# Hybrid decoder trunk on 8 cores: 96 dummy matmuls ahead of TensorE's program, other load gates, and another place in the order for the sample lane

## What was changed

It has four parts. Ahead of its list PE runs 96 matmuls of the constant tile ONES with itself (128x128 by 128x128) into bank 7, which nothing reads; they wait for nothing but ONES. `GATES` holds the first three weight loads back until row 0 of lane 0 (instead of row 1) has landed, and the others until row 0 of lane 1 (instead of row 3). The sample lane's rows are issued at loads 160 + c instead of 40 + c. And the numbers that set the order are others: `SLAG` 50 for 60; the stretch in which the sample lane goes ahead begins at layer 1's mixer (`bv`) and no longer at layer 1's `dn`; within it the rank is `EARLY_RANK`, 2 as before; the planner counts 0.10 us for an `rst` piece (4 matmuls of one column) instead of 0.26.

```diff
-SLAG = 60
+SLAG = 50
-EARLY = (("dn", 1), ("up", 2))
+EARLY_RANK = 2
+NWARM = 96
+EARLY = (("bv", 1), ("up", 2))
-GATES = ((0, 1, 0), (3, 3, 1))
+GATES = ((0, 0, 0), (3, 0, 1))
...
             if t == 2:
-                lands = 40 + c
+                lands = 160 + c
...
-            rst.append(self.add("rst", (pi, t, c), "pe", 0.26, lag=0.26 + PE_LAG, after=[q], behind=rst[-1:], rank=0,
+            rst.append(self.add("rst", (pi, t, c), "pe", 0.10, lag=0.10 + PE_LAG, after=[q], behind=rst[-1:], rank=0,
...
-            return 2 if p.pos < last_pos - SLAG or self.early[0] <= p.pos < self.early[1] else 5
+            if self.early[0] <= p.pos < self.early[1]:
+                return EARLY_RANK
+            return 2 if p.pos < last_pos - SLAG else 5
...
+            w.wait_ge("const", 1)
+            for _ in range(NWARM):
+                e.matmul(PS[:, NBANK - 1, 0:128], lhsT=ONES[:, :], rhs=ONES[:, :], start=True, stop=True)
             for p in O.order["pe"]:
```

## The program it belongs to

```python
def trunk(x, conv_prev, pool_prev, ffn_prev, start_pos, ...):
    for i in range(DEPTH):
        kind, j = i % N_MIXERS, i // N_MIXERS
        h = rmsnorm(x, g_mix[i])
        if kind == 0:      # bg, cg, v = split(h @ w_in, 3); (bg * conv3(cg * v)) @ w_out
            y, st = short_conv_mixer(h, conv_prev[j], a_w_in[j], a_conv[j], a_w_out[j])
        elif kind == 1:    # u, v = split(h @ w_in, 2); mixes rmsnorm(v) inside chunks of 128 tokens
            y, v = chunk_mlp_mixer(h, b_w_in[j], b_g_v[j], b_w_s[j], b_bias[j], b_w_out[j])
        else:              # causal means over 2, 4, 8, 16 tokens, then a matmul per group
            y, st = pool_mixer(h, pool_prev[j], start_pos, c_w_group[j], c_scale[j])
        x = x + y
        h = rmsnorm(x, g_ffn[i])
        # g, a = split(h @ w_up, 2); (silu(conv3(g) + b) * a) @ w_down
        y, st = conv_ffn(h, ffn_prev[i], f_w_up[i], f_conv[i], f_conv_b[i], f_w_down[i])
        x = x + y
    return rmsnorm(x, g_final), ...
```

## Where the time went without the edit

| | |
|---|---|
| median of 3 runs | 2701.35 us (2700.0 to 2702.66) |
| profiled execution, time | 2701.96 us |
| its span on the slowest core (core 5) | 2700.3 us |
| spans of the eight cores | 2692.4 to 2700.3 us |
| PE busy, core 5 | 2661.1 us of 2700.3 |
| DVE, ACT, POOL busy | 1631.4, 1272.3, 390.3 us |

### Its profile

One profiled execution on the slowest core, in us unless ns is written; L12 is line 12 of the kernel. 1 busy time (PEld: TensorE's weight loads), 2 busy tenths in 40 slices (PEclk: granted clock), 3 DMA queues, 4 the chain that ended last, 5 costly groups with the idle time before them and its releaser, 6 DMA issues.

```text
span 2700.3 us, 46390 instructions; the slowest of 8 cores (2692.4 to 2700.3 us)
## 1 busy us (share of the span) xinstructions
PE 2661.1 (99%) x14858; PEld 1307.4 (48%) x14858; DVE 1631.4 (60%) x2757; ACT 1272.3 (47%) x3183; POOL 390.3 (14%) x750
## 2 busy tenths in 40 slices
PE   7999999999999999999999999999999999999998
PEld 3444444444544444444455555555564455555555
DVE  6666356653775456655767644776559654567644
ACT  3365224653564224643346632456447653246642
POOL 3111111111011111112011111111120111111110
PEclk9999999999999999999999999999999999999999
DMA  9645445545355555556544444444462344443443
GB/s 186 98 71 74 72 70 83 78 73 74 54 85 74 76 79 74 83 75 111 140 59 76 69 65 77 90 67 71 66 106 53 54 65 78 68 71 63 75 66 99
DMA packets 118651, 214.07 MB, mean 79 GB/s; under 512 B 13200, under 2 KB 31888, under 8 KB 118416
## 3 DMA queue, kind: packets, MB, share of 16 engines
q0 software_dynamic: 104256, 185.64, 46.6%
q1 hardware_dynamic: 14160, 25.46, 2.8%
HBM read 384.36 MB, written 12.29 MB: 147 GB/s over the span
## 4 chain that ended last, share of the span: by engine, by line
PE 95%; DVE 2%; DMA 2%; issue 1%; ACT 0%; SPq 0%; POOL 0%; DVEq 0%; ACTq 0%; POOLq 0%
PE PS L853 61%; PE PS L864 30%; PE PS L879 2%; DMA WR<-wstream 1%; DMA X<-xT 1%; DVE H L1145 1%; PE PS L935 1%; PE PS L922 0%; PE PS L888 0%; PE PS L870 0%; PE PS L872 0%; DMA X<-xsT 0%; DVE T L1174 0%; DVE X L1220 0%; SPq L1393 0%
## 5 line engine op out<-in xcount | busy, mean ns | idle before, releaser
L853 PE MATMUL PS<-H,WR 128*128 128x512 bf16 (+1 forms) x9280 | 1767.5, 348 | 9.0 <-DVE H L1145 3.9
L853 PEld LDWEIGHTS PS<-H,WR 128*128 128x128 bf16 x9280 | 833.2, 98 | 893.8 <-issue 22.4
L864 PE MATMUL PS<-IN,WR 128*128 128x512 bf16 (+1 forms) x4448 | 866.4, 347 | 0.2 <-issue 0.2
L1323 POOL DMA_DIRECT2D WR<-wstream x724 | 382.9, 534 | 2232.6 <-PE PS L853 1457.9
L864 PEld LDWEIGHTS PS<-IN,WR 128*128 128x128 bf16 x4448 | 395.5, 98 | 405.1 <-issue 0.4
L1252 DVE SCALAR_TENSOR_TENSOR T<-G,PV,T 128x512 f32<-128x512 f32 (+1 forms) x520 | 346.6, 670 | 393.3 <-ACT T L1012 346.9
L1009 ACT COPY G<-PS 128x512 f32<-128x512 f32 (+1 forms) x440 | 231.0, 525 | 359.8 <-PE PS L853 357.7
L1256 DVE SCALAR_TENSOR_TENSOR T<-G,PV,T 128x512 f32<-128x512 f32 (+1 forms) x520 | 342.9, 668 | 27.6 <-DVE T L1252 0.9
L1017 ACT ACTIVATE T<-T 128x512 f32<-128x512 f32 (+1 forms) x440 | 243.2, 565 | 227.3 <-DVE T L1256 221.4
L1272 DVE TENSOR_TENSOR IN<-PS,T 128x512 bf16<-128x512 f32 (+1 forms) x440 | 263.5, 608 | 113.0 <-ACT T L1017 81.9
L980 ACT ACTIVATE SQ<-X 128x512 f32<-128x512 f32 (+2 forms) x266 | 148.4, 564 | 379.6 <-DVE X L1226 331.3
(11 more groups left out here) (98 smaller groups left out, 782.0 us busy)
## 6 DMA issues: line engine op xcount, KB each, us to landing
WR<-wstream POOLq DMA_DIRECT2D x596, 256.0 KB, 4.3
WR<-wstream POOLq DMA_DIRECT2D x128, 224.0 KB, 3.7
yT<-X SPq DMA_DIRECT2D x32, 256.0 KB, 6.3
X<-xT SPq DMA_DIRECT2D x16, 256.0 KB, 8.4
IN<-xT SPq DMA_DIRECT2D x16, 256.0 KB, 7.6
STFS<-st_f SPq DMA_DIRECT2D x4, 352.0 KB, 5.0
o_fs<-STFS SPq DMA_DIRECT2D x4, 352.0 KB, 2.5
U<-st_p SPq DMA_DIRECT2D x1, 960.0 KB, 4.8
```

What stands on the lines that cost most here:

```text
L853: ins = e.matmul(bank_of(p, n), lhsT=wv[:, k, :], rhs=H[:, k, t0:t0 + n], start=k == 0, stop=k == KC - 1)
L864: ins = e.matmul(bank_of(d["first"], n), lhsT=wv[:, k - d["lo"], :], rhs=inner(d["pi"], d["i"], conv, t, k), start=k == 0, stop=k == d["nk ...
L1323: e.dma_start(out=WR[:, lo:lo + a].rearrange("p (a b) -> p a b", a=2), in_=wstream[src:src + 128 * a].rearrange("(p a b) -> p a b", p=128, ...
```

## A guess before measuring

PE, busy 99% on core 5, was taken as the bound, losing time to waits and cold clock at four places. Terms summed to -10.1 on core 5, -7.3 on core 6 (2690.4); +1.7 -0.6 gave 2691.5 us, range 2687.0 to 2698.0.

## Timing with the edit

The kernel needs nearly the same time, 0.31% less.

The changed kernel takes 2692.91 us (median of 8 runs), the kernel before 2702.28 us (median of 8 runs beside them). The ratio is 0.9969, 95% interval [0.9958, 0.998]: 0.3% faster. The forecast was 2691.5 us. The kernel before, run again beside the experiments on three chips, had 2702.9, 2701.8 and 2702.0, so a difference of less than 1 us between two experiments says nothing.

The account below looks back on a forecast made before the run.

Parts of the forecast that it names:

- The dummies, 0: Start of the kernel: the 96 dummy matmuls cost nothing and save nothing; taken as 0, bounds 0 and -0.9 us.
- The gates, +1.5: Start: the second gate's earlier load burst shares DMA with lane 1's rows; +1.5 us, bounds -0.6 and +4.5.
- the two rates for the rows' queue: Start: lane 1's rows beside the load burst move 0.06 MB a us (+4.5 us) or 0.11 (-0.6 us).
- the dear end: Rival, 12%: at the start, lane 1's rows move at 0.06 MB a us, costing +4.5 us; total 2694.5 us.
- The sample lane's rows, -5.1 and -3.6: Sample lane's first `stat`, around 130 us: wait and cold clock vanish; -5.1 us on core 5, -3.6 on core 6.
- The bank wait at 727 us and the norm behind it, -0.7 and -1.8: Layer 2, pass 0: the 1.36 us bank wait shrinks, -0.7 us; one more group fills the norm at 747 us, -1.8.
- The norm of pass 1, -5.0 on core 5 and -3.7 on core 6: Near 2090 us: one more wide group and a moved `tap1` cut the 3.67 us wait to 1.3; clock stays up.
- The sample run in the mixer, +1.0: Layer 1's mixer, pass 1: 8 short group pairs in a row make PE wait for DVE; +1.0 us, bounds 0 and 3.
- The stall did not move: Rival, 12%: the last `xsT` row is as late at the sample `stat`'s new place; costs 5.1 us, total 2696.6.
- no start starved: Rival, 5%: the burst of 23 loads starves lane 1's rows at the start; total 2708.2 us.
- the bank wait did not stay: Rival, 10%: the bank wait at 727 us stays and the sample run in the mixer costs 3 us; total 2694.2.
- all waits go: Rival, 8%: all waits go and the start saves, -1.0 and -2.1 us; total 2688.4 us.

## Looking back

### Why the prediction was right, and which of its steps were not

The forecast of 2691.5 us was 1.4 under the median, and its case, the likeliest, is the one that came. The mechanism held at each place that it named, but part of the nearness is luck. The sum ended on core 6 with 2690.4 us, and the slowest core took 2690.5; that was core 3, which gained only 5.8 us since it waits 1.74 us for input rows. The prediction has no term for this place, though core 5 had waited 1.30 us there before. On the two cores that it worked out, core 6 gained 7.6 us where 7.3 were said, and core 5 11.5 where 10.1 were: the start cost less than said, and the input rows gave 0.9. (The sum for core 5 prints -4.8 for the norm of pass 1; its -10.1 comes out with the -5.0 worked out above it.) The steps, one by one:

- **The dummies, 0:** right, for the reason given. The start is paced by rows, `nrm` and weights, and even a clock that is up at the first `stat`, as with 170 dummies, is down again (0.50 from 18 to 22 us) behind the wait for `nrm`.
- **The gates, +1.5:** the term was mis-sized; +0.1 was measured, inside the scatter of the start. The bounds of -0.6 and +4.5 held. Of the two rates for the rows' queue, the one near 0.06 MB a us was wrong here: from 21 to 23 us it moved 0.31 and 0.17 MB, against 0.30 and 0.23 before. The reason is not one of the two rates, but that the burst, issued at 20.13 us and not at 19.1, had no packet run before 22 us. Lane 1's rows were in time, and PE's waits for weights near 30 us are gone. The row of 12 to 14 us that made the dear end, 141 packets against 73, doesn't come again in the changed kernel:

```profile
q0 software_dynamic: 105, 0.19, 67.9%
q1 hardware_dynamic: 107, 0.19, 40.5%
```

The Trainium skill ("DMA: Bandwidth & Descriptors", section on queues, rings and completion order) says that a DMA engine takes turns, packet by packet, between the queues that it has work for. The 105 against 107 agree with it; the 24 against 97 from 22 to 23 us are no test of it, for the burst's packets only begin there (6 in the first half of that us, 18 in the second). By that rule this part would have given -0.6.
- **The sample lane's rows, -5.1 and -3.6:** right; by themselves they gave 4.4 us in the median and 5.6 of lost time at the place. The waiting part came with every stall seen, the part at 1.2 GHz is chance: with only the order changed, the same stall lost 2.9 us on average and not 5.6.
- **The bank wait at 727 us and the norm behind it, -0.7 and -1.8:** 1.36 us became 0.55 and the norm keeps 0.33; -2.1 in all where -2.5 was said.
- **The norm of pass 1, -5.0 on core 5 and -3.7 on core 6:** the mechanism is right, one wide group more behind the `stat` and a clock that stays up. The wait fell from 3.67 to 1.85 us and not to 1.3: the group covers its 1.73, and the `tap1` that moved behind brings nearly nothing. That is -4.5 on core 5 and -3.3 on average over the four cores. That the clock stays up was an assumption, and it held on every core of the changed kernel whose record is complete; of 45 such records of kernels with this order 4 lost it, at 1.8 us each.
- **The sample run in the mixer, +1.0:** +1.3 in the mixer, 0.5 of it given back behind it. On most cores it is +0.9, in waits for DVE as forecast (0.19 and 0.49 us on core 5); the rest is the new wait for weights, which the prediction did not name.
- **The rivals.** The stall did not move, no start starved, the bank wait did not stay. Nor did all waits go, the one rival that would have been faster: 1.85 us are left at the norm, and the start saved nothing.

One thing the prediction did not say is what the experiments brought out: it summed the order's places as if each were a gain of its own. They hang together. Put back any one of the three numbers, and 4 to 6 us of the 9 are lost; the rst number alone gives nothing.

### What to carry to other kernels

Where an order is planned by numbers, don't judge them one at a time: compare whole sets, and read place by place what each did. Before you spend an experiment on the start, see how far two executions of one kernel differ there: a difference read from one core of each, like my 1.2 us, may be theirs and not the change's. And a load that nothing waits for yet, here the sample lane's rows, is best issued where its place has some us to spare, since behind a stall of 2 to 4 us the low clock may cost another 1.3 to 2 us.

### What the hardware showed that I had not expected

**A wait of 2 to 3 us loses the clock or doesn't.** In one execution core 5 idled 2.66 us and went on at 2.4 GHz, core 6 idled 2.05 us and fell to 1.2 GHz. In the changed kernel a wait of 1.85 us left PEclk at 1.00 on core 5; with 170 dummies, PE on core 7 at the same place:

```profile
2083.06 17.17 PE L860 MATMUL PS<-H,WR 128*128 128x512 bf16 x71 [1.99 <-DVE IN L1279]
```

Its window of 2084 to 2088 us:

```profile
2084.00:2088.00 4.00, 4.00 (x14) 1.52 (x13) 3.91 (x8) 3.17 (x14) 0.53 (x1) 0.64 0.00 0
```

14 matmuls in 4 us, where 20 ran on core 5 in the changed kernel: some 1.3 us lost by the clock in this window (an estimate: 6 times 0.216) and 1.8 at the whole place, after a wait of nearly the same length. In the same execution core 1 waits 2.00 us and loses the clock too, and cores 3 and 5 wait 1.83 us and keep it. My assumption that so short a wait leaves the clock up held in the profile after, and not always. The Trainium skill ("TensorE: Matmul & The Clock Gate", Part 1) says that the activity which decides the clock is counted in stretches that run free of the kernel, so that the same kernel shows other counts of slow matmuls from run to run; these rows agree, in that like waits in one kernel end both ways.
